# mLSTM units with tokens on partitions: weighted scores stationary, values and a column of ones moving

### What is the reference?

```
s   = (q k^T) * w_intra                       # scores, weighted by exp(dmat - m_row)
num = w_inter * (q C) + s v
den = w_inter * (q n) + sum(s)
h   = num / max(|den|, exp(-m_row))
C'  = a_prev * C + sum_s a_k k v^T ;  n' = a_prev * n + sum_s a_k k
```

### What was edited?

Outputs of step C stand with tokens on partitions. The weighted scores and the weighted queries become the stationary operands. What moves is the values with a column of ones behind each head's 64 (`NH` = 65), and the state with the normaliser as a column of its own (two heads side by side, 130 columns). A unit's numerators and denominators are four groups of 65 columns in one PSUM bank, and the state sums take 130 columns of each of the two banks. VectorE works with four denominators a token and multiplies with a broadcast; the limit `exp(-m_row)` comes as columns through the step `ct` (a third set of transposes), so the weight rows that are spread by DMA halve. Step B writes the two row halves to two banks, in turn and without the wait between. VectorE waits for the state sums before it reads the numerators, and TensorE waits for all earlier state updates before step C, not only for those of the same direction. The outputs `HB` are turned back in two new steps, `ht`, of five transposes each, and the output gate reads the result. At the end of the plan `p2 4` and `ada 5` move ahead of the last two units, and these ahead of the gate's first tile.

```
@@ -67,7 +68,8 @@
     ("B", 3), ("rows", 6), ("ad", 7), ("C", 2), ("cc", 1), ("B", 4), ("rows", 7), ("ad", 8), ("C", 3), ("cx", 1),
     ("B", 5), ("rows", 8), ("ad", 9), ("C", 4), ("cb", 1), ("B", 6), ("rows", 9), ("ad", 10), ("C", 5), ("pz", 0),
     ("B", 7), ("rows", 10), ("ad", 11), ("C", 6), ("pl", 0), ("pz", 1), ("B", 8), ("rows", 11), ("ada", 4), ("C", 7),
-    ("B", 9), ("pl", 1), ("C", 8), ("o", 0), ("p2", 4), ("ada", 5), ("C", 9), ("o", 1), ("p2", 5)]
+    ("B", 9), ("pl", 1), ("p2", 4), ("ada", 5), ("C", 8), ("C", 9), ("o", 0), ("ht", 0), ("o", 1), ("ht", 1),
+    ("p2", 5)]
 
 AD_BLOCKS = [range(4 * i, 4 * i + 4) for i in range(4)] + [range(24 + 2 * i, 26 + 2 * i) for i in range(8)]
...
-        V = sb("V", [P, TILES, DG])
+        V = sb("V", [P, TILES, HEADS, NH])
-        HA = sb("HA", [P, 2, TOK])
+        HB = sb("HB", [P, TILES, DG])
-        WE = sb("WE", [P, 2, 2, P])
+        WE = sb("WE", [P, 2, P])
-        CST = sb("CST", [P, 2, 2, 2, P])
+        HN = sb("HN", [P, HEADS, DH])
+        CST = sb("CST", [P, 2, 2, 2 * NH])
...
-        COLS = sb("COLS", [P, TILES, 2, 64])
+        COLS = sb("COLS", [P, TILES, 3, 64])
...
+        DEN = sb("DEN", [P, HEADS])
...
-        psQ, psM = PAIR[2][:, 0:512], PAIR[2][:, 512:1024]
+        psQ = PAIR[2][:, :].rearrange("p (b x) -> p b x", b=2)
-        weight_rows = nc.dram_tensor("weight_rows", (2, HEADS, TILES, 2, P), F32).ap()
+        weight_rows = nc.dram_tensor("weight_rows", (2, HEADS, TILES, P), F32).ap()
...
+        def num(n):
+
+            return psNB[n % 2][:, 0:HEADS * NH]
+
+        def state_sum(n, j):
+
+            return psNB[(n + j) % 2][:, HEADS * NH:HEADS * NH + 2 * NH]
+
-
...
+        goal[PLAN.index(("C", 8))] = goal[PLAN.index(("C", 9))] = UPTO[("C", 9)] + 1
...
-                    pool.dma_start(WEB[n % 3][DH * b:DH * b + DH, :, :, :],
-                                   weight_rows[d, b:HEADS:2, g, :, :].partition_broadcast(DH)).then_inc(we_in[n % 3], 16)
+                    pool.dma_start(WEB[n % 3][DH * b:DH * b + DH, :, :],
+                                   weight_rows[d, b:HEADS:2, g, :].partition_broadcast(DH)).then_inc(we_in[n % 3], 16)
...
-                w = COLS[:, g, 1, 32 * d:32 * d + HEADS].unsqueeze(2).to_broadcast([P, HEADS, DH])
+                w = COLS[:, g, 2, 32 * d:32 * d + HEADS].unsqueeze(2).to_broadcast([P, HEADS, DH])
...
-                    act.wait_ge(rows_ready, 1)
-                    act.activation(WR[:, :, :, :], WR[:, :, :, :], ACT.Exp).then_inc(wr_exp, 1)
-                    act.activation(COLS[:, :, 1, :], t[:, 0:TOK].rearrange("p (g k n) -> p g k n", g=TILES, k=2)[:, :, 1, :],
+                    act.activation(COLS[:, :, 1:3, :],
+                                   t[:, 0:192 * TILES].rearrange("p (g k n) -> p g k n", g=TILES, k=3)[:, :, 1:3, :],
+                    act.activation(WR[:, :, 0, :], WR[:, :, 0, :], ACT.Exp).then_inc(wr_exp, 1)
...
-                        act.wait_ge(y_made, 1)
+                        wait_copied(act, ("ht", 0))
...
                     if n > 1:
                         dve.wait_ge(psN_full, n - 1)
                     if g:
-                        dve.tensor_tensor(QW[:, :, :], QK[:, 0:2, cols(g)], WE[:, :, 0, :], ALU.mult)\
+                        dve.tensor_tensor(QW[:, :, :], QK[:, 0:2, cols(g)], WE[:, :, :], ALU.mult)\
                             .then_inc(qw_ready, 1)
                     dve.wait_ge(e_ready, n + 1)
                     dve.wait_ge(psQ_full, n + 1)
-                    dve.tensor_tensor(XE[:, :, :], XE[:, :, :], psQ.rearrange("p (h n) -> p h n", h=HEADS), ALU.mult)\
+                    S = XE[:, :, :].rearrange("p (j b) n -> p b j n", b=2)
+                    dve.tensor_tensor(S, S, psQ[:, :, 0:2 * P].rearrange("p b (j n) -> p b j n", j=2), ALU.mult)\
                         .then_inc(s_ready, 1)
                 elif kind == "C":
                     g, d = MUNITS[n]
                     WE = WEB[n % 3]
                     dve.wait_ge(psN_full, n + 1)
-                    num = psNB[n % 2].rearrange("p (j k n) -> p j k n", j=2, k=2)
-
-                    link(dve.scalar_tensor_tensor(out=WE[:, :, 1, :], in0=num[:, :, 1, :], scalar=-1.0,
-                                                  in1=WE[:, :, 1, :], op0=ALU.mult, op1=ALU.max))
-                    link(dve.tensor_tensor(WE[:, :, 1, :], num[:, :, 1, :], WE[:, :, 1, :], ALU.max))
-                    link(dve.reciprocal(WE[:, :, 1, :], WE[:, :, 1, :]))
+                    if (g, d) in UPD:
+                        dve.wait_ge(psC_full, UPD.index((g, d)) + 1)
+                    top = num(n).rearrange("p (h n) -> p h n", h=HEADS)
+                    below, least = top[:, :, DH], COLS[:, g, 1, 32 * d:32 * d + HEADS]
+
+                    link(dve.scalar_tensor_tensor(out=DEN[:, :], in0=below, scalar=-1.0, in1=least,
+                                                  op0=ALU.mult, op1=ALU.max))
+                    link(dve.tensor_tensor(DEN[:, :], below, DEN[:, :], ALU.max))
+                    link(dve.reciprocal(DEN[:, :], DEN[:, :]))
+                    share = DEN[:, :].unsqueeze(2).to_broadcast([P, HEADS, DH])
+                    out = HB[:, g, :].rearrange("p (h n) -> p h n", h=HEADS)
                     if second(n):
-                        link(dve.tensor_tensor(WE[:, :, 1, :], num[:, :, 0, :], WE[:, :, 1, :], ALU.mult))
-                        dve.tensor_tensor(HA[:, :, cols(g)], HA[:, :, cols(g)], WE[:, :, 1, :], ALU.add).then_inc(n_read, 1)
+                        link(dve.tensor_tensor(HN[:, :, :], top[:, :, 0:DH], share, ALU.mult))
+                        dve.tensor_tensor(out, out, HN[:, :, :], ALU.add).then_inc(n_read, 1)
                     else:
-                        dve.tensor_tensor(HA[:, :, cols(g)], num[:, :, 0, :], WE[:, :, 1, :], ALU.mult).then_inc(n_read, 1)
+                        dve.tensor_tensor(out, top[:, :, 0:DH], share, ALU.mult).then_inc(n_read, 1)
                     dve.wait_ge(n_read, n + 1)
                     if (g, d) in UPD:
-                        upd = psM.rearrange("p (j k n) -> p j k n", j=2, k=2)
-                        dve.wait_ge(psC_full, UPD.index((g, d)) + 1)
                         t = 0 if d else P - 1
                         for h in range(HEADS):
                             o, j = DH * (h % 2), h // 2
                             r = slice(o, o + DH)
+                            own = slice(NH * (h % 2), NH * (h % 2) + NH)
+                            upd = state_sum(n, j)[r, own]
                             if g == 0:
-                                dve.tensor_copy(CSO[r, d, j, :], upd[r, j, 0, o:o + DH])
-                                last = dve.tensor_copy(NS[r, d, j:j + 1], upd[r, j, 1, 0:1])
+                                dve.tensor_copy(CSO[r, d, j, :], upd[:, 0:DH])
+                                last = dve.tensor_copy(NS[r, d, j:j + 1], upd[:, DH:NH])
                             else:
-                                last = dve.scalar_tensor_tensor(out=CST[r, d, j, :, o:o + DH],
-                                                                in0=CST[r, d, j, :, o:o + DH],
-                                                                scalar=WE[r, j, 0, t:t + 1],
-                                                                in1=upd[r, j, :, o:o + DH], op0=ALU.mult, op1=ALU.add)
+                                last = dve.scalar_tensor_tensor(out=CST[r, d, j, own], in0=CST[r, d, j, own],
+                                                                scalar=WE[r, j, t:t + 1], in1=upd,
+                                                                op0=ALU.mult, op1=ALU.add)
                         last.then_inc(c_read, 1)
                         dve.wait_ge(c_read, UPD.index((g, d)) + 1)
-                    if n == len(MUNITS) - 1:
-                        output_gate(0)
                 elif kind == "cx":
 
                     t = wait_filled(dve, s)
...
                     last.then_inc(drained[USE[s][0]], 1)
                 elif kind == "pz":
                     pool_tile(n)
-                elif kind == "o" and n:
-                    output_gate(n)
-
-            def output_gate(n):
-
+                elif kind == "ht":
+                    output_gate(s)
+
+            def output_gate(s):
+
+                n = s[1]
+                t = wait_filled(dve, s)
                 wait_copied(dve, ("o", n))
                 if n == 0:
                     dve.wait_ge(states_out, 16 * 8)
-                dve.tensor_tensor(Y[:, n, :], TMP[:, :], HA[:, n, :], ALU.mult).then_inc(y_made, 1)
+                dve.tensor_tensor(Y[:, n, :], TMP[:, :], t[:, 0:TOK], ALU.mult).then_inc(drained[USE[s][0]], 1)
 
             def pool_tile(j):
 
...
                     pe.wait_ge(rows_ready, 1)
                     t = wait_free(pe, s)
                     for g in range(TILES):
-                        for b, src in enumerate((AR, LF)):
-                            o = P * g + 64 * b
```

(53 more changed lines are left out.)

42 lines of the change are left out of this document (22 added, 20 removed).

### What does the profiler show before the change?

One profiled execution on the slowest core, in us unless ns is written; L12 is line 12 of the kernel. 1 busy time (PEld: TensorE's weight loads), 2 busy tenths in 40 slices (PEclk: granted clock), 3 DMA queues, 4 the chain that ended last, 5 costly groups with the idle time before them and its releaser, 6 DMA issues.

```text
span 865.2 us, 12952 instructions
## 1 busy us (share of the span) xinstructions
PE 817.0 (94%) x4875; PEld 725.9 (84%) x4875; DVE 534.6 (62%) x775; ACT 344.8 (40%) x550; POOL 87.0 (10%) x118
## 2 busy tenths in 40 slices
PE   3779999999999979889999999999999999999996
PEld 1569999988886658659999999999999987878785
DVE  3883185786869456976555555555655566655864
ACT  3783252312212224765343434243434332335542
POOL 2630003121110026120000000000000000000000
PEclk9689999999999979899999999999999999999999
DMA  9872117568524575344223131322222234643661
GB/s 292 282 204 77 46 52 208 147 121 167 159 61 122 181 244 171 120 124 123 83 64 96 54 92 50 95 73 73 73 73 73 73 108 135 203 138 102 213 216 78
DMA packets 99950, 109.54 MB, mean 127 GB/s; under 512 B 6999, under 2 KB 79863, under 8 KB 99655
## 3 DMA queue, kind: packets, MB, share of 16 engines
q1 hardware_dynamic: 94103, 95.77, 36.8%
q0 software_dynamic: 3952, 11.53, 5.2%
q10 hardware_dynamic: 1856, 1.71, 0.6%
HBM read 106.19 MB, written 2.82 MB: 126 GB/s over the span
## 4 chain that ended last, share of the span: by engine, by line
PE 83%; DVE 7%; DMA 5%; ACT 3%; issue 2%; SPq 0%; DVEq 0%; ACTq 0%
PE PAIR L1589 47%; PE PAIR L1766 22%; PE PAIR L1599 3%; DMA RAW<-in_ada_w_dram 3%; PE PAIR L1535 2%; PE PAIR L1550 2%; DVE WLO L1057 1%; ACT WHI L809 1%; PE PAIR L1726 1%; PE PAIR L1721 1%; PE PAIR L1702 1%; DMA RAW<-in_w_out_dram 1%; PE PAIR L1737 1%; DVE T L1435 1%; DMA RAW<-in_w_in_dram 1%
## 5 line engine op out<-in xcount | busy, mean ns | idle before, releaser
L1589 PE MATMUL PAIR<-Hhi,WHI 128*128 128x320 f32 x960 | 224.2, 312 | 6.5 <-DVE Hlo L1418 3.5
L1589 PE MATMUL PAIR<-Hlo,WHI 128*128 128x320 f32 x960 | 222.6, 310 | 0.0
L1589 PE MATMUL PAIR<-Hhi,WLO 128*128 128x320 f32 x960 | 222.5, 310 | 0.0
L1057 DVE TENSOR_TENSOR WLO<-RAW,WHI 128x1024 fp32r<-128x1024 f32 (+1 forms) x112 | 140.5, 1265 | 59.0 <-ACT WHI L809 53.6
L1589 PEld LDWEIGHTS PAIR<-Hhi,WHI 128*128 128x128 f32 x960 | 161.9, 189 | 8.2 <-issue 7.7
L1589 PEld LDWEIGHTS PAIR<-Hhi,WLO 128*128 128x128 f32 x960 | 162.4, 189 | 0.0
L1589 PEld LDWEIGHTS PAIR<-Hlo,WHI 128*128 128x128 f32 x960 | 162.2, 189 | 0.0
L809 ACT ACTIVATE WHI<-RAW 128x1024 fp32r<-128x1024 f32 (+1 forms) x112 | 115.7, 1048 | 36.0 <-DMA RAW<-in_ada_w_dram 13.8
L1766 PE MATMUL PAIR<-WHI,ASHI 128*128 128x512 f32 x282 | 91.0, 404 | 8.8 <-DVE GATE L1129 5.2
L1011 ACT ACTIVATE UP<-PAIR 128x128 f32<-128x128 f32 x132 | 36.6, 351 | 140.0 <-PE PAIR L1589 140.0
L1766 PE MATMUL PAIR<-WHI,ASLO 128*128 128x512 f32 x282 | 90.2, 401 | 0.0
(11 more groups left out here) (230 smaller groups left out, 887.4 us busy)
## 6 DMA issues: line engine op xcount, KB each, us to landing
RAW<-in_ada_w_dram SPq DMA_DIRECT2D x48, 512.0 KB, 4.5
RAW<-in_ffn_up_dram SPq DMA_DIRECT2D x44, 512.0 KB, 3.7
RAW<-in_ffn_down_dram SPq DMA_DIRECT2D x44, 512.0 KB, 3.7
RAW<-in_w_in_dram SPq DMA_DIRECT2D x20, 512.0 KB, 5.1
RAW<-in_w_out_dram SPq DMA_DIRECT2D x16, 512.0 KB, 4.6
WE<-weight_rows POOLq DMA_DIRECT2D x20, 128.0 KB, 5.0
out_dram<-X SPq DMA_DIRECT2D x5, 512.0 KB, 5.4
X<-in_x_sample_dram POOLq DMA_DIRECT2D x4, 512.0 KB, 6.5
```

The source lines that it names most:

```text
L1057: dve.tensor_tensor(WLO[:, u % RING, 0:w], RAW[:, u % RING, 0:w], WHI[:, u % RING, 0:w].bitcast(F32), ALU.subtract).then_inc(lo_split, 1)
L1589: last = pe.matmul(t[:, 512 * half:512 * half + HALF], w[:, n_or_slot, cols(k)], h[:, k, HALF * half:HALF * half + HALF], start=(k == 0 an ...
```

### What were the times without the change?

| | |
|---|---|
| median of 3 runs | 865.85 us (865.77 to 867.04) |
| the profiled execution | 866.88 us, its span 865.2 us |
| TensorE busy | 817.0 us, 94% of the span |
| VectorE / ScalarE / POOL busy | 534.6 / 344.8 / 87.0 us |
| share of TensorE in the chain that ended last | 83% |
| mean granted TensorE clock | 0.970 |

### Faster or slower?

New time over old: 0.985, so faster.

The median is 853.2 us (851.59 to 855.69, four runs) against 866.19 (865.77 to 867.04): ratio 0.985, 95% interval 0.983 to 0.987, 13 us less. The forecast, 847, was 6 us too fast; the range, 838 to 856, holds the time. The profiled execution took 851.59, its span 849.9.

What follows compares the result with a forecast made beforehand. TensorE was taken to bound the ten-unit mLSTM stage (busy 167.0 of 168.5 us). Terms -22.85 + 5.2 + 1.7 - 2.9 - 2.3 - 1.0 + 3.4 = -18.75; 866.88 - 18.75 - 1.03 = 847.1, given as 847; range 838 to 856.

Steps and rivals of the forecast that it cites:

- TensorE's own work: Stage with ten mLSTM units: numerators and state sums -17.9, scores -6.0, added transposes +0.3 and +0.75; sum -22.85 us.
- The start: Before the second unit's scores: weight-row exponential and spreads move later; first pair issued ten us early, costed at nothing.
- VectorE's chains: Behind feature tiles: TensorE waits for buffers VectorE frees, 0.85 and 1.3 (conv), about 3.0 (pooling); give-back +5.2 us.
- Splits and loads: VectorE's queue in the stage: splits of next weights, wanted by TensorE a feature tile (7 us) later; given no cost.
- The end: Stage's end, gate row block moved ahead of the last two units: wait of 1.7 us, tail -2.9.
- The tail: After the last gate tile: 7.23 us becomes sigmoid, row product, gate sum and hops, 4.3; -2.9.
- The wait of 1.7: Before the first turn-back of outputs: TensorE's path 16.75 us, VectorE done at about 18.5, so TensorE waits 1.7.
- The clock: Old low clock and gap gone, -2.3; 1.0 back at the output projection; two of four new waits slow it, +3.4 us.
- Rival 3: Numerators and scores: light array use brings low clock, 1.7 us a stretch; decides from thirteen, 869 with fifteen; chance 0.06.
- rival 1: TensorE's relief meets more waits: half rows serial +3.0, late load at the end +2.5, low clock +3.4; about 855; chance 0.18.
- The basis: Whole kernel: sum against the profiled 866.88 us, then subtract 1.03 to reach the median.
- -18.75: Whole kernel: forecast sum of all terms against the profiled execution, in us.

Runs made afterwards that it cites:

- Rows first: Changed kernel with the columns of modulation ahead of the unit's scores on every engine: 854.6 us, ratio 0.985 to the kernel before.
- the first profile: First profiled execution of the changed kernel, without further edits: 851.59 us; median of its runs 853.2 us, ratio 0.985 to the kernel before.
- the second profile: The changed kernel itself, without edits, measured and profiled again beside the follow-up runs: 858.0 us, ratio 0.990 to the kernel before.
- the old end: Changed kernel with the plan's end in its old order, ninth unit's numerators and first output-gate tile ahead of the gate row block: 869.1 us, ratio 1.002 to before.
- sums alone later: Changed kernel with only the four outputs of the normaliser sums issued three units later on ScalarE: 851.6 us, ratio 0.983 to the kernel before.

### Why was the prediction right, and where it failed?

*TensorE's own work.* Right: -22.85 forecast, -23.2 to -24.8 between the profiles. Numerators and state sums 1.78 (1.8 forecast), a period without a wait 12.1 (12.3); first two units 0.84 + 0.50 = 1.34 (1.35). (12 x 0.11 is 1.32, not the 1.35 written; it moves nothing.) Scores were cheaper than the 0.8 taken: 0.65, -7.6 in place of -6.0. An instruction with 65 columns costs 0.098, nearer to the 0.11 taken than to the transposes' 0.076. The Trainium skill (TensorEngine Tiling (Array Packing), Instruction Overhead) lets moving columns decide little up to about 60; the runs agree in that (0.092 at 33), not in the low price that I had drawn from it.

*The start.* Costed at nothing, and TensorE has no wait from the transposes to 170.9.

*VectorE's chains.* Right in place and size: 1.3, 0.85 and 3.0 forecast, 1.4, 1.0 and 3.3 measured. Rows first showed what they are: the buffer, held until the score product.

*Splits and loads.* This step failed. I had written that the splits queued on VectorE are wanted a feature tile later, and costed them at nothing. That asks when TensorE needs the weights. It doesn't ask what VectorE does next: the conv product, which frees a buffer. And it assumed that the weights had landed. The load took 18 us in both kernels, in sight in the trace of before, as were landing times of 10 to 14 us for its neighbours beside 3 to 6 earlier. Cost 2.5 in the first profile, up to 6.2 in others.

*The end.* The tail came out at 4.27 (4.3 forecast), from the sigmoid's start at 291.96 on:

```profile
291.96 0.71 ACT TMP L925
...
296.23 43.59 PE PAIR L1783 x180
```

The wait of 1.7 was missing; ScalarE's copy, queued behind an exponential that waits for VectorE, held TensorE for 2.2 one step earlier. I had followed TensorE's and VectorE's order there, not ScalarE's. Both sit on one path, so the sum was hardly hurt; that a wait not foreseen stood in for the one foreseen is luck.

*The clock.* Two places with 1.7 each was what the first profile shows (3.3 us lost), by luck: one of them is the wait not foreseen, and the second profile lost 9.0, others with these waits 5.4 to 8.6, in two to four places, many with 6.8 us (12.0 in five with the old end). The size was taken from one stretch behind a wait of 0.6. In this stage 24 of 26 waits of about 2 us and more had low clock with them, often twice as long; the two without are the 2.5 of the late load in the first profile and the 2.5 before the first turning. Rival 3, which needed thirteen stretches, stayed far off; part of rival 1 (late load, low clock at most waits) came true, and 855 was its price.

*The basis.* Subtracting 1.03 to reach the median took scatter for a difference. Runs of before spread from 863.4 to 869.9 later, those of after from 851.6 to 860.3. The forecast range holds the first four runs of after (851.6 to 855.7) and only one of the six later ones (853.5 to 860.3): its upper end had too little room for low clock and the late load.

Together: 2.5 for the load, 2.2 of scatter ahead of the stage, less 0.8 at the output projection and 0.35 of work, make the 3.5 between -18.75 and -15.3. The rest, to 6, is the basis: 1.03, and 1.6 by which the median lies above the profiled execution. That these are low clock, the late load and scatter at the start is what the other profiles suggest; the executions without a profile can't be taken apart.

### What carries over to other kernels?

When a stage gets shorter, look up for each load in it the time from issue to use in the old trace, also of those that nobody waits for: a load that was covered by 5.3 us became a wait of 2.5 when the time between its issue and its use fell by 7.4. Ask of each waiting instruction what stands behind it on its engine, on all engines that share the step, and not only when its own result is wanted. Price a new TensorE wait of 2 us and more at its idle time, and allow for 1.7 to 3.4 us of low clock beside it: 24 of 26 had it in this stage, 5 of 14 at one place behind it. Taking out three such waits was worth 9 to 14 us here, the change itself 9 to 13.

### What did the runs show of the hardware?

- Four small outputs, 512 values of 4 bytes each on its own, raised the landing of 512 KB loads from 3 to 8 us to between 11 and 14 where they were issued by themselves (sums alone later), and to between 10 and 22 together with the other four outputs, for some 20 us. The Trainium skill (DMA: Bandwidth & Descriptors, Why small descriptors are slow (HBM only)) puts a fixed cost on each piece; the runs agree in that single values held up loads and rows of 256 bytes did not, and add that loads on another queue pay for it.
- Half-row f32 matmuls into two banks overlap whichever order they are issued in: eight in 0.65 us.
- With 128 stationary columns, 33 and 65 moving columns cost the same: 0.37 and 0.39 us for four, 1.79 and 1.78 for a unit's sixteen instructions.
- The same wait has low clock with it in one execution and not in the next: 4 of 8 at 1.4 us, 5 of 14 at 3.25 us in the output projection. Once it came with no gap of TensorE above 0.06 us in the 21 us ahead of it.
